# A second gated hidden tile, and layer 1's output projection issued within the next tile

### Which function is being tuned?

```python
def recurrent_layer(x, conv_buf, h0, pos, g, ...):          # layer 0
    xb, gate = jnp.split(rmsnorm(x, g) @ w_in, 2, axis=-1)
    xc, new_buf = causal_conv(xb, conv_buf, conv_w, conv_b)
    hs, hT = rg_lru(xc, h0, pos, w_r, b_r, w_i, b_i, lam)   # h = a_t * h + b_t
    return x + (hs * jax.nn.silu(gate)) @ w_out, new_buf, hT

def pool_layer(x, pool_buf, pos, g, ...):                   # layer 1
    xb, gate = jnp.split(rmsnorm(x, g) @ w_in, 2, axis=-1)
    ext = jnp.concatenate([pool_buf, xb], axis=1)
    # causal means over windows 2, 4, 8, 16 (one for each quarter of the channels), minus xb
    z = (jnp.einsum('btgi,gij->btgj', pooled, w_grp).reshape(B, T, D_POOL) + b_grp) * scale
    return x + (z * jax.nn.silu(gate)) @ w_out, ext[:, -15:]

# y = rmsnorm(layer1(layer0(x)), final_norm); the states of both layers are returned too
```

### What does the change do?

`HG` gets a second buffer: layer 0 writes the first, layer 1 of a prompt tile the second. For tiles 0, 1 and 2 the output projection of layer 1 is no longer issued at the end of the layer; eight pieces (128 tokens by 512 columns: eight matmuls and the residual addition) go into a queue, and `layer0` of the next tile takes one piece off it at each of four places in every round, in PSUM banks 0 and 1. Tile 3 and the sample tile keep their order. The sample group's pool state `H1s` now lies in the second buffer's memory, so its rows are loaded after tile 3's layer 1 and transposed within the sample tile; the staging buffers of the state outputs are dealt out otherwise.

```diff
-        HG = sb("HG", [128, NCH, T], BF16)
+        HGt = [sb("HG0", [128, NCH, T], BF16), sb("HG1", [128, NCH, T], BF16)]
+        HG = HGt[0]
...
-        H1s = sb("H1s", [128, NCH, 15 * NSEQ_S], F32)
+        H1s = HGt[1][:].rearrange("p c t -> p (c t)").bitcast(F32)[:, 0:NCH * 15 * NSEQ_S].rearrange(
+            "p (c r) -> p c r", r=15 * NSEQ_S)
...
+        drainq = []
+
+        def drain1(n=1):
+            while drainq and n > 0:
+                t_, s_, half = drainq.pop(0)
+                psi = half
+                np_ = t_.npart
+
+                def f(e, t_=t_, s_=s_, half=half, psi=psi, np_=np_):
+                    last = None
+                    for k in range(NCH):
+                        last = e.matmul(PS[psi][0:np_, :], lhsT=HGt[1][:, k, s_ * 128:s_ * 128 + np_],
+                                        rhs=W_out[1][:, k, half * 512:(half + 1) * 512], start=(k == 0), stop=(k == NCH - 1))
+                    return last
+                S.run("pe", f, reads=bHG2[1] + bW_out[1], writes=[bPS[psi]])
+                Xh = XBt[t_.xb][0:np_, s_, half * 512:(half + 1) * 512]
+                S.run("dve", lambda e, Xh=Xh, psi=psi, np_=np_: e.tensor_tensor(out=Xh, in0=PS[psi][0:np_, :], in1=Xh, op=ALU.add),
+                      reads=[bPS[psi], bXB[t_.xb][s_]], writes=[bXB[t_.xb][s_]])
                 n -= 1
 
         def layer0(tl, next_tl):
...
             for j in range(4):
                 if j + 1 <= 3:
                     A1evac(0, tl, j + 1)
+                drain1()
                 if j == 3:
+                    drain1(99)
                     out_part1(0, tl)
                 E0a(tl, j)
+                drain1()
                 if j + 1 <= 3:
                     A1silu(0, tl, j + 1)
                     CASTRI(tl, j + 1)
+                drain1()
                 E0b(tl, j)
+                drain1()
                 if j + 1 <= 3:
                     TANHV(tl, j + 1)
...
-                if i == 3:
+                if i == 3 and not tl.defer1:
                     out_part1(1, tl)
...
+        def load_pool_rows():
+            for j in range(15):
+                dst = XBt[0][:, 2, :] if j < 8 else XBt[0][:, 3, :]
+                jj = j if j < 8 else j - 8
+                S.dma(lambda e, j=j, jj=jj, dst=dst: e.dma_start(out=dst[jj * 16:(jj + 1) * 16, :], in_=st_pool[:, j, :]),
+                      "ld_pool", writes=[bXB[0][2], bXB[0][3]])
+
+        def pool_state_transposes():
+            bH1all = bH1[False] + bHG2[1]
+            rows_to_fm(XBt[0][:, 2, :], [bXB[0][2], bXB[0][3]], 128, lambda c: H1s[:, c, 0:128], [bH1all] * NCH, 4, multi=True)
+            rows_to_fm(XBt[0][:, 3, :], [bXB[0][2], bXB[0][3]], 112, lambda c: H1s[:, c, 128:240], [bH1all] * NCH, 5, multi=True)
 
         def state_transposes():
...
-            rows_to_fm(SRX[2], bXB[1], 128, lambda c: H1s[:, c, 0:128], bH1[False], 6)
-            rows_to_fm(SRX[3], bXB[1], 112, lambda c: H1s[:, c, 128:240], bH1[False], 7)
...
+            tl.defer1 = tl.prompt and nxt is not None and nxt.prompt
...
                 emit_rows(lambda c: H0s[:, c, :], bH0[False], 48, 4, 5, SRO[0], bSRO[0],
                           [(o_conv_s[:, j, :], j * 16, 16) for j in range(3)], "st_m3")
-                emit_rows(lambda c: HSTs[:, c, :], bHST[False], 16, 4, 5, SRO[1], bSRO[1], [(o_lru_s, 0, 16)], "st_m1")
+                emit_rows(lambda c: HSTs[:, c, :], bHST[False], 16, 4, 5, SRO[0], bSRO[0], [(o_lru_s, 0, 16)], "st_m3")
+                pool_state_transposes()
...
-            for s in range(tl.nsub):
-                out_part2(1, tl, s)
+            if tl.defer1:
+                for s in range(tl.nsub):
+                    for half in range(2):
+                        drainq.append((tl, s, half))
+            else:
+                for s in range(tl.nsub):
+                    out_part2(1, tl, s)
+            if tl.prompt and nxt is not None and not nxt.prompt:
+                load_pool_rows()
```

More of the change, by code:

```diff
@@ L224, in build_program @@
         bXS = [Buf("xs0"), Buf("xs1")]
-        bUTs, bHGc = [Buf("ut%d" % i) for i in range(4)], [Buf("hg%d" % c) for c in range(NCH)]
+        bUTs = [Buf("ut%d" % i) for i in range(4)]
+        bHG2 = [[Buf("hg%d_%d" % (p_, c)) for c in range(NCH)] for p_ in range(2)]
+        bHGc = bHG2[0]
         bJUNK = Buf("junk")
@@ L311, in build_program, with rows_to_fm @@
             S.run("dve", lambda e, g=g: e.reciprocal(out=RC[:, g, :], in_=RC[:, g, :]), reads=[bRC], writes=[bRC])
-        def rows_to_fm(src, bsrc, nrows, dst_fn, bdst, psi):
+        def rows_to_fm(src, bsrc, nrows, dst_fn, bdst, psi, multi=False):
             for half in range(2):
@@ L326, in rows_to_fm @@
                     S.run("dve", lambda e, c=c, cc=cc: e.tensor_copy(out=dst_fn(c), in_=PS[psi][:, cc * 128:cc * 128 + nrows]),
-                          reads=[bPS[psi]], writes=[bdst[c]])
+                          reads=[bPS[psi]], writes=(bdst[c] if multi else [bdst[c]]))
         wq = []
@@ L514, in f @@
                     for i_, k in enumerate(KORD[l][0:6]):
-                        last = e.matmul(PS[psi][0:np_, :], lhsT=HG[:, k, s * 128:s * 128 + np_],
+                        last = e.matmul(PS[psi][0:np_, :], lhsT=HGt[l][:, k, s * 128:s * 128 + np_],
                                         rhs=W_out[l][:, k, half * 512:(half + 1) * 512],
@@ L518, in f @@
                 return last
-            S.run("pe", f, reads=[bHGc[k] for k in KORD[l][0:6]] + bW_out[l],
+            S.run("pe", f, reads=[bHG2[l][k] for k in KORD[l][0:6]] + bW_out[l],
                   writes=[bPS[2 * s + half] for (s, half) in groups])
@@ L523, in out_part2 @@
             b, np_ = tl.xb, tl.npart
+            hs = l if tl.prompt else 0
             for half in range(2):
@@ L531, in f @@
                         k = KORD[l][i_]
-                        last = e.matmul(PS[psi][0:np_, :], lhsT=HG[:, k, s * 128:s * 128 + np_],
+                        last = e.matmul(PS[psi][0:np_, :], lhsT=HGt[hs][:, k, s * 128:s * 128 + np_],
                                         rhs=W_out[l][:, k, half * 512:(half + 1) * 512],
@@ L535, in f @@
                     return last
-                S.run("pe", f, reads=bHGc + bW_out[l], writes=[bPS[psi]])
+                S.run("pe", f, reads=bHG2[hs] + bW_out[l], writes=[bPS[psi]])
                 Xh = XBt[b][0:np_, s, half * 512:(half + 1) * 512]
@@ L772, in Z1dve @@
                 zt = A2Mt[mi][:, 0:Tt]
-                S.run("dve", lambda e, c=c, q=q, zt=zt: e.tensor_tensor(out=HG[:, c, 0:Tt], in0=zt, in1=SG[q][:, 0:Tt],
+                S.run("dve", lambda e, c=c, q=q, zt=zt: e.tensor_tensor(out=HGt[1][:, c, 0:Tt], in0=zt, in1=SG[q][:, 0:Tt],
                                                                         op=ALU.mult),
-                      reads=[bA2M[mi], bSG[q]], writes=[bHGc[c]])
+                      reads=[bA2M[mi], bSG[q]], writes=[bHG2[1][c]])
         alias_bufs = [bV[0], bV[1], bXC[0], bXC[1]]
@@ L783, in flush_final @@
                 final_piece(*pending_final.pop(0))
+                n -= 1
+        drainq = []
[14 more added lines that the diff above has]
+                      reads=[bPS[psi], bXB[t_.xb][s_]], writes=[bXB[t_.xb][s_]])
                 n -= 1
@@ L1024, in build_program @@
         S.dma(lambda e: e.dma_start(out=SRX[1][0:16, :], in_=st_lru), "ld_sr", writes=bXB[1])
[L1025 to L1029, removed]
+        S.newsem("ld_pool")
+        def load_pool_rows():
[8 more added lines that the diff above has]
+            rows_to_fm(XBt[0][:, 3, :], [bXB[0][2], bXB[0][3]], 112, lambda c: H1s[:, c, 128:240], [bH1all] * NCH, 5, multi=True)
         def state_transposes():
@@ L1062, in build_program @@
                 sample_layers(tl, 1)
-                emit_rows(lambda c: H1s[:, c, 0:128], bH1[False], 128, 4, 5, SRO[2], bSRO[2],
+                emit_rows(lambda c: H1s[:, c, 0:128], bH1[False], 128, 4, 5, SRO[1], bSRO[1],
                           [(o_pool_s[:, j, :], j * 16, 16) for j in range(8)], "st_m0")
-                emit_rows(lambda c: H1s[:, c, 128:240], bH1[False], 112, 4, 5, SRO[0], bSRO[0],
-                          [(o_pool_s[:, j, :], (j - 8) * 16, 16) for j in range(8, 15)], "st_m3")
-            for s in range(tl.nsub):
-                out_part2(1, tl, s)
+                emit_rows(lambda c: H1s[:, c, 128:240], bH1[False], 112, 4, 5, SRO[2], bSRO[2],
+                          [(o_pool_s[:, j, :], (j - 8) * 16, 16) for j in range(8, 15)], "st_m2")
+            if tl.defer1:
[7 more added lines that the diff above has]
+                load_pool_rows()
             if tl.prompt and nxt is not None and not nxt.prompt:
@@ L1078, in build_program @@
                 flush_final()
-        emit_rows(lambda c: H0p[:, c, :], bH0[True], 3, 4, 5, SRO[1], bSRO[1], [(o_conv_p, 0, 3)], "st_m1")
-        emit_rows(lambda c: HSTp[:, c, :], bHST[True], 1, 4, 5, SRO[2], bSRO[2], [(o_lru_p, 0, 1)], "st_m2")
```

(4 more changed lines are left out.)

### What does the profiler show before the change?

The page is one execution under the profiler, slowest core; times in us unless marked ns, Lnnn a source line. Parts: engine busy times, 40 slices in busy tenths (PEclk is TensorE's granted clock), DMA queues, the critical chain, the costliest instruction groups (busy, mean ns, idle before and its releaser), DMA issues.

```text
span 705.0 us, 8514 instructions; the slowest of 8 cores (699.1 to 705.0 us)
## 1 busy us (share of the span) xinstructions
PE 488.7 (69%) x2352; PEld 217.5 (31%) x2352; DVE 457.0 (65%) x670; ACT 343.5 (49%) x554; POOL 145.4 (21%) x270
## 2 busy tenths in 40 slices
PE   0487666898865687976766669786566989761645
PEld 0222224443322233433222234333222434341332
DVE  0658876583668876846488767736688667457262
ACT  0357863243078753533388835531878626324211
POOL 4213312120301113323011132312011223121000
PEclk9988888799899788999889899999876889996766
DMA  8999990300000000150000000430000001202003
GB/s 185 160 170 165 156 148 17 120 1 0 1 1 0 1 0 1 39 172 29 0 1 0 0 1 1 151 89 1 0 1 0 1 0 43 93 2 119 16 11 66
DMA packets 19845, 34.65 MB, mean 49 GB/s; under 512 B 3539, under 2 KB 12755, under 8 KB 19798
## 3 DMA queue, kind: packets, MB, share of 16 engines
q0 software_dynamic: 13552, 13.63, 13.9%
q1 hardware_dynamic: 6246, 20.46, 10.0%
HBM read 37.75 MB, written 9.97 MB: 68 GB/s over the span
## 4 chain that ended last, share of the span: by engine, by line
PE 38%; DVE 27%; ACT 16%; issue 12%; POOL 3%; DMA 2%; DVEq 1%; ACTq 0%; POOLq 0%; SPq 0%
PE PS L494 20%; PE PS L515 6%; DVE TMP L620 5%; PE PS L532 4%; DVE H L682 4%; DVE UT L472 3%; ACT JUNK L419 3%; DVE EXT L593 2%; DVE TMP L679 2%; DMA XSreg<-vecs 2%; DVE TMP L616 2%; ACT TMP L608 2%; ACT A2M L764 2%; PE PS L755 2%; ACT TMP L644 1%
## 5 line engine op out<-in xcount | busy, mean ns | idle before, releaser
L494 PE MATMUL PS<-UT,W_in 128*128 128x512 bf16 x1024 | 262.0, 421 | 10.6 <-DVE UT L472 10.6
L494 PEld LDWEIGHTS PS<-UT,W_in 128*128 128x128 bf16 x1024 | 109.4, 107 | 161.0 <-issue 65.1
L515 PE MATMUL PS<-W_out,HG 128*128 128x512 bf16 x288 | 73.7, 421 | 13.2 <-ACT TMP L608 9.0
L620 DVE SCALAR_TENSOR_TENSOR TMP<-EXT,VT,TMP 128x512 f32<-128x512 f32 x96 | 72.1, 751 | 10.7 <-DVE TMP L620 0.5
L638 PE MATMUL PS<-XCB,W_r 128*128 128x512 bf16 x32 | 16.0, 501 | 82.2 <-ACT XCB L628 45.4
L532 PE MATMUL PS<-W_out,HG 128*128 128x512 bf16 (+1 forms) x256 | 63.9, 412 | 11.9 <-DVE HG L773 9.1
L608 ACT ACTIVATE TMP<-PS 128x512 f32<-128x512 f32 x64 | 35.8, 598 | 61.6 <-PE PS L494 44.5
L538 DVE TENSOR_TENSOR XB<-PS,XB 128x512 f32<-128x512 f32 (+1 forms) x68 | 45.1, 688 | 30.0 <-PE PS L532 25.9
L596 ACT ACTIVATE EXT<-PS 128x512 f32<-128x512 f32 x32 | 19.1, 598 | 83.8 <-PE PS L494 53.3
L450 POOL TENSOR_SCALAR XSreg<-XB,SS 128x1024 bf16<-128x1024 f32 (+1 forms) x34 | 37.9, 1118 | 65.1 <-ACT SS L423 44.0
L515 PEld LDWEIGHTS PS<-W_out,HG 128*128 128x128 bf16 x288 | 30.1, 106 | 58.5 <-issue 32.3
(11 more groups left out here) (142 smaller groups left out, 658.9 us busy)
## 6 DMA issues: line engine op xcount, KB each, us to landing
y_p<-XB SPq DMA_DIRECT2D x16, 512.0 KB, 3.4
XB<-x_p SPq DMA_DIRECT2D x12, 512.0 KB, 4.8
W_in<-a_w_in POOLq DMA_DIRECT2D x4, 1024.0 KB, 30.6
W_in<-b_w_in POOLq DMA_DIRECT2D x4, 1024.0 KB, 22.9
XB<-x_p SPq DMA_DIRECT2D x1, 2048.0 KB, 12.7
W_out<-a_w_out POOLq DMA_DIRECT2D x2, 1024.0 KB, 51.0
W_out<-b_w_out POOLq DMA_DIRECT2D x2, 1024.0 KB, 27.1
XB<-st_pool SPq DMA_DIRECT2D x15, 64.0 KB, 5.5
```

The costliest lines, as they stand in the source:

```text
L494: last = e.matmul(PS[psi][:, 0:Tt], lhsT=W_in[l][:, k, m * 128:(m + 1) * 128], rhs=UT[:, k, 0:Tt], start=(k == 0), stop=(k == NCH - 1))
L515: last = e.matmul(PS[psi][0:np_, :], lhsT=HG[:, k, s * 128:s * 128 + np_], rhs=W_out[l][:, k, half * 512:(half + 1) * 512], start=(i_ == 0 ...
L620: S.run("dve", lambda e, k=k: e.scalar_tensor_tensor(out=xc, in0=ext[:, k * St:k * St + Tt], scalar=vcol(c, V_CW0 + k), in1=xc, op0=ALU.mu ...
```

### How long did it take before?

| what | value |
|---|---|
| time, median of 2 runs | 705.43 us (704.41 to 706.45) |
| the profiled execution | 706.5 us, span 705.0 us on the slowest core |
| spans of the 8 cores | 699.1 to 705.0 us |
| mean granted TensorE clock by core | 0.851 to 0.859 |
| TensorE (PE) busy | 488.7 us, 69% |
| VectorE (DVE) busy | 457.0 us, 65% |
| ScalarE (ACT) busy | 343.5 us, 49% |
| GpSimd (POOL) busy | 145.4 us, 21% |
| chain that ended last | PE 38%, DVE 27%, ACT 16%, issue 12% |

### What was expected?

The prediction took a chain of waits, running through TensorE around the end of layer 1, as the bound. Its sum was 705.4 - 18 + 17 + 2, about 706 us, range 694 to 717.

### Faster or slower?

Change in run time: +0.62%.

The changed kernel takes 710.38 us (median of 11 runs, 707.11 to 713.43); the kernel before, measured with it, 705.96 us (10 runs). The ratio is 1.0062, with a 95% interval of 1.0042 to 1.0083: slower by 0.6%, some 4.4 us. It is a ratio of fast runs: two slow ones of the kernel before, of 731.20 and 735.63 us, are not in it. The profiled execution took 708.9 us, with spans of 701.5 to 707.4 us.

A forecast was written before the change was run, and what follows sets the result against it.

The forecast's parts named there:

- Layer 1 gains 6 us in each of three tiles, 18 us: End of layer 1 in three prompt tiles: taking the output projection off the chain gains 6 us each, 18 in all.
- the next tile's rows would keep it below the 9.6 us of the 36 matmuls: End of layer 1: at most 9.6 us come free, 6 counted, as the norm reads rows still arriving and VectorE needs longer.
- Layer 0 pays 6 to 8 us in each tile, less 3 us in all, 17 us: Layer 0 of the next tile: returning matmuls and additions cost 6 to 8 us, some 20 in all, less 3.
- TensorE has room there: Layer 0 of the next tile: TensorE has room for the 64 returning matmuls, VectorE less; no separate size given.
- VectorE pays with additions and with waits for TensorE: Layer 0: 2.1 us of additions and 1 to 2 us of waiting, twice for each tile.
- The 3 us taken off for faster matmuls: Layer 0: matmuls run faster after a busier TensorE, taking 3 us off the some 20 us cost.
- an addition in front of the scan holds VectorE up: Layer 0: three of each four additions, 0.70 us each, stand between the convolution and the multiply-and-scan, which is on the chain.
- The pool state loses 2 us net: Pool state transposes: leaving tile 0 gains 6.7 us, returning in the sample tile costs about 8 to 9; net 2 lost.
- the wait was named: Sample tile: a wait for a store in front of the pool state's transposes, within the about 8 to 9 us loss.
- 0.70 was forecast: Layer 0: one addition on VectorE costs 0.70 us.

### Why was the prediction right in its size, and where it was off?

706 us was forecast, no change within 2%, and 710.38 us was measured, inside the range of 694 to 717. The main cause of the outcome: moving the output projection gains and costs the same, and the pool state, whose memory the second tile now takes, costs 4 us by its move. With that move alone, in the kernel before, the time rose by a factor of 1.0058; with the whole change by 1.0062. The intervals leave some 0.3% either way for the rest.

*Layer 1 gains 6 us in each of three tiles, 18 us.* Right in the sum: 8.3, 4.7 and 4.6 us, 17.6 in all, once the 6.0 us that tile 0 gains by the pool state's move are taken out. It was also said that the next tile's rows would keep it below the 9.6 us of the 36 matmuls. That is what the trace after shows at the end of tile 1's layer 1: two stores and a load of 3.95, 5.41 and 3.65 us on the chain, one behind another. With the stores of the first two tiles left out this stage of tiles 1 and 2 became shorter by 1.6 and 0.9 us in the mean and by about 3 us on the slowest core. Tile 0, in whose layer 1 no output is stored, gained most.

*Layer 0 pays 6 to 8 us in each tile, less 3 us in all, 17 us.* Right in the sum: 6.0, 6.4 and 5.2 us, 17.6 in all, and with the pieces left out layer 0 was back at 86 us. The reason given was half of it, so that the sum came out so close is in part luck. The prediction said that TensorE has room there and that VectorE pays with additions and with waits for TensorE. The additions without the matmuls cost 3.6 us for each tile; the matmuls without the additions cost 2.4 us, because, by the trace, they stand in TensorE's order before the gate matmuls of the next round and fill 7.07 us where it had idled 3.51; that order was not varied by itself. TensorE was indeed busy only 58 us of the 86 before, but room within a round is the wait in front of one instruction. The 3 us taken off for faster matmuls were not measured by themselves: the input projection behind the first four pieces took 7.07 us where it had taken 9.12, but all the TensorE work of the stage without the pieces only 57.0 us instead of 58.0. That an addition in front of the scan holds VectorE up, and with it the loop, was right: with the third piece moved behind the scan, with the same work, 7.5 us came back over the three tiles, and the kernel became faster than the one before, ratio 0.9966.

*The pool state loses 2 us net: 6.7 us gained in tile 0, 8 to 9 us lost in the sample tile.* This is the term that was mis-sized. With the move alone tile 0 gained 6.0 us and the sample tile lost 10.3 us, 4 us net. With the transposes left out the sample tile's stage fell from 50.0 to 39.4 us, so the price in place is 10.6 us: four groups of transposes and copies in which TensorE and VectorE wait for each other, and a wait of 3.68 us on VectorE for the store out of a staging buffer that is used twice, which the transposes behind it bring onto the chain. On the slowest core the projection began 13.4 us after the first copy of state rows instead of 2.7: 4.4 us up to the end of that wait and 9.0 behind it. In the prediction the wait was named, but too little was left for it beside the 6.7 us that the same transposes had taken in tile 0. What the wait alone costs was not tried: with the transposes gone it cost nothing.

An addition took 0.69 us, where 0.70 was forecast. The Trainium skill (VectorE: DVE Perf Modes, section The TRN2 errata) has a formula for an fp32 addition that gives 691 ns at 512 columns; the trace agrees with 688 ns, here with one operand in PSUM.

### What carries over to other kernels?

When work is moved out of a stage into another, price its new place in both engines' program order: a short instruction in front of the one that closes a loop costs nearly its full time and its own wait as well, even where the engine is idle a quarter of the stage. Here three additions and their waits put the multiply back by 3.7 us, two by 1.6. Put it behind the instruction that releases the others; here one line's move was worth 1%. And price what has to make room: the memory for a second buffer was paid with 4 us net, 10 us of them lost in a tail where few instructions overlap, and this was all of the loss within the intervals.

### What did the runs show of the hardware?

Work that was taken out or put in moved TensorE's granted clock, which mixes its two levels of 1.2 and 2.4 GHz. Layer 0 of tile 2, with its 240 matmuls and transposes and no pieces, had a granted clock of 0.80 and 61.79 us busy when layer 1 ahead of it had lost its projection too; with 64 matmuls more it had 0.87 and 71.33 us busy, so the 64, which by themselves took 14.30 us, added 9.5. Before the change, with the projection run at the end of layer 1, the same 240 had 0.86 and 57.98 us. The stage itself was no longer at 0.80 than at 0.86 (86.1 and 85.9 us in the mean of the cores).

Before the change a gate matmul behind an idle gap of 3.51 us still took 0.38 us; the next one, behind a further gap of 2.25 us, took 0.59 us at the lower level (granted clock 0.50 from 364.0 to 364.9). After the change the gap there was as long, 2.24 us, but 32 matmuls more had run ahead of it, and the gate matmul took 0.38 us (granted clock 1.00 from 351.3 to 352.1).

At the other place it went the other way: layer 1 of tile 1, now without its projection, had a granted clock of 0.81 after the change, and 0.94 before, with all of its 240 matmuls and transposes:

```profile
263.50:318.90 55.40, 38.12 (x176) 17.58 (x176) 33.97 (x44) 24.64 (x41) 16.90 (x30) 0.81 0.24 77
```

```profile
273.20:334.90 61.70, 51.59 (x240) 22.66 (x240) 39.12 (x52) 24.62 (x41) 17.77 (x30) 0.94 0.23 69
```
